# Residual adds behind four norms split between GpSimd and VectorE

**Trace summary.** The page is one execution under the profiler, slowest core; times in us unless marked ns, Lnnn a source line. Parts: engine busy times, 40 slices in busy tenths (PEclk is TensorE's granted clock), DMA queues, the critical chain, the costliest instruction groups (busy, mean ns, idle before and its releaser), DMA issues. The chain is left out here.

```text
span 3193.0 us, 35353 instructions
## 1 busy us (share of the span) xinstructions
PE 2872.2 (90%) x13108; PEld 2335.5 (73%) x13108; DVE 1673.5 (52%) x2675; ACT 1055.9 (33%) x1565; POOL 147.9 (5%) x136
## 2 busy tenths in 40 slices
PE   3979997999999788898889999878799888999999
PEld 3855586999999677677658888555455677888887
DVE  7757777645646444344244444433499734344443
ACT  3324434221312423223242233443455322232222
POOL 0000000000000000000000000000176000000000
PEclk7989998999999888778799999876799988999999
DMA  5210041323223101001013223111122212222222
GB/s 212 99 46 1 1 152 66 124 101 118 105 105 121 43 27 34 22 25 40 27 53 99 99 93 98 64 42 33 34 69 66 66 64 66 93 98 92 97 92 93
DMA packets 68002, 237.97 MB, mean 75 GB/s; under 512 B 7680, under 2 KB 8192, under 8 KB 67776
## 3 DMA queue, kind: packets, MB, share of 16 engines
q1 hardware_dynamic: 64224, 229.23, 21.3%
q10 hardware_dynamic: 3680, 7.42, 0.8%
HBM read 234.52 MB, written 2.10 MB: 74 GB/s over the span
## 5 line engine op out<-in xcount | busy, mean ns | idle before, releaser
L428 PE MATMUL DP<-HH,WL 128*128 128x512 f32 (+1 forms) x1920 | 737.1, 384 | 89.6 <-DVE HL L581 53.6
L429 PE MATMUL DP<-HH,WH 128*128 128x512 f32 (+1 forms) x1920 | 714.5, 372 | 0.0
L430 PE MATMUL DP<-HL,WH 128*128 128x512 f32 (+1 forms) x1920 | 714.4, 372 | 0.0
L421 DVE TENSOR_TENSOR WL<-RAW,WH 128x1024 fp32r<-128x1024 f32 x327 | 402.2, 1231 | 332.5 <-ACT WH L412 321.7
L412 ACT ACTIVATE WH<-RAW 128x1024 fp32r<-128x1024 f32 x327 | 343.8, 1052 | 486.7 <-PE DP L430 414.7
L428 PE MATMUL DP<-A,WL 128*128 128x384 f32 (+1 forms) x1296 | 476.1, 367 | 21.7 <-DVE A L2246 11.1
L428 PEld LDWEIGHTS DP<-HH,WL 128*128 128x128 f32 x1920 | 368.4, 192 | 163.7 <-issue 63.3
L430 PE MATMUL DP<-A,WH 128*128 128x384 f32 (+1 forms) x1296 | 471.3, 364 | 0.0
L429 PE MATMUL DP<-A,WH 128*128 128x384 f32 (+1 forms) x1296 | 471.2, 364 | 0.0
L429 PEld LDWEIGHTS DP<-HH,WH 128*128 128x128 f32 x1920 | 368.6, 192 | 53.4 <-issue 9.9
L430 PEld LDWEIGHTS DP<-HL,WH 128*128 128x128 f32 x1920 | 367.8, 192 | 46.3
(11 more groups left out here) (321 smaller groups left out, 3372.8 us busy)
## 6 DMA issues: line engine op xcount, KB each, us to landing
RAW<-in_stream SPq DMA_DIRECT2D x423, 512.0 KB, 3.3
MATS<-in_ssm ACTq DMA_DIRECT2D x16, 256.0 KB, 2.6
X<-in_x SPq DMA_DIRECT2D x8, 384.0 KB, 9.9
BW<-in_rel ACTq DMA_DIRECT2D x4, 512.0 KB, 3.5
out<-X SPq DMA_DIRECT2D x8, 256.0 KB, 2.5
COND<-in_cond SPq DMA_DIRECT2D x1, 1024.0 KB, 4.8
CONST<-in_const SPq DMA_DIRECT2D x1, 256.0 KB, 5.0
COS<-in_rope SPq DMA_DIRECT2D x1, 256.0 KB, 11.8
```

Source lines behind the costliest of these rows:

```text
L421: dve.tensor_tensor(WL[:, w, :], RAW[:, nxt.u % RING, :], WH[:, w, :].bitcast(F32), ALU.subtract).then_inc(raw_done[nxt.u % RING], 1)
L428: pe.matmul(out, al, bh, start=first, stop=False)
L429: pe.matmul(out, ah, bh, start=False, stop=False)
L430: return pe.matmul(out, ah, bl, start=False, stop=last)
```

**Starting point.**

- median of three runs: 3192.03 us (3191.3 to 3195.34)
- profiled execution, its own time: 3194.8 us
- its span, first to last instruction: 3193.0 us
- granted TensorE clock, mean: 0.92 of full speed
- TensorE busy: 2872.2 us, 90%
- VectorE busy: 1673.5 us, 52%
- ScalarE busy: 1055.9 us, 33%
- GpSimd busy: 147.9 us, 5%

**Task.**

```python
def rms_norm(x, gain):
    xf = x.astype(jnp.float32)
    y = xf * lax.rsqrt(jnp.mean(xf * xf, axis=-1, keepdims=True) + NORM_EPS)
    return (y * gain.astype(jnp.float32)).astype(x.dtype)

def modulate(x, gain, shift, scale):
    return rms_norm(x, gain) * (1 + scale) + shift
...
        x_lat = x_lat + m_lat[2] * rms_norm(y_lat, g_post_mix[i])
        f_lat = channel_mlp(modulate(x_lat, g_pre_mlp[i], m_lat[3], m_lat[4]), w_mlp_in[i], w_mlp_out[i])
        x_lat = x_lat + m_lat[5] * rms_norm(f_lat, g_post_mlp[i])
```

**Change tried.** In all four residuals the add of the even blocks of features (k = 0, 2, 4, 6) leaves VectorE and goes to GpSimd, in a new function `residual_even`; VectorE keeps the odd ones. The finished even blocks are counted on a semaphore of their own, `norm_x_even`, and ScalarE waits for one or the other by the block's parity. GpSimd's program gets the four calls at the places that keep it in step with its clears of `Y`.

```diff
-                elif kind == "sum" and step in ("term", "x"):
-                    count += parts if step == "term" else KT
+                elif kind == "sum" and step in ("term", "x", "x_even"):
+                    count += parts if step == "term" else KT // 2
...
-                if k >= 1:
+                if k >= 1 and k % 2 == 0:
                     norm_wait(dve, nm, "term", np_ * k)
                     dve.tensor_tensor(X[:, k - 1, 0:tokens], X[:, k - 1, 0:tokens], Y[:, k - 1, 0:tokens],
                                       ALU.add).then_inc(sem("norm_x"), 1)
+
+        def residual_even(pool, nm, tokens):
+
+            np_ = len(parts_of(tokens))
+            for k in range(0, KT, 2):
+                norm_wait(pool, nm, "term", np_ * (k + 1))
+                pool.tensor_tensor(X[:, k, 0:tokens], X[:, k, 0:tokens], Y[:, k, 0:tokens], ALU.add).then_inc(sem("norm_x_even"), 1)
+
+        def residual_wait(e, nm, k):
+
+            norm_wait(e, nm, "x" if k % 2 else "x_even", k // 2 + 1)
...
-            norm_wait(pool, "post0", "x", KT)
+            residual_even(pool, "post0", T)
+            norm_wait(pool, "post0", "x", KT // 2)
+            norm_wait(pool, "post0", "x_even", KT // 2)
             for k in range(KT):
                 pool.memset(Y[:, k, :], 0.0).then_inc(sem("y_zero"), 1)
 
-            norm_wait(pool, "post2", "x", KT)
+            residual_even(pool, "post1", T)
+            residual_even(pool, "post2", LAT)
+            norm_wait(pool, "post2", "x", KT // 2)
+            norm_wait(pool, "post2", "x_even", KT // 2)
             for k in range(KT):
                 pool.memset(Y[:, k, 0:LAT], 0.0).then_inc(sem("y_zero"), 1)
 
 
+            residual_even(pool, "post3", LAT)
...
             for k in range(KT):
-                norm_wait(act, "post0", "x", k + 1)
+                residual_wait(act, "post0", k)
                 norm_square(act, "pre1", Xk(T), T, k)
```

More of the change, by code:

```diff
@@ L1344, in _ @@
             for k in range(KT):
-                norm_wait(act, "post1", "x", k + 1)
+                residual_wait(act, "post1", k)
                 norm_square(act, "pre2", Xk(T), T, k)
@@ L1443, in _ @@
             for k in range(KT):
-                norm_wait(act, "post2", "x", k + 1)
+                residual_wait(act, "post2", k)
                 norm_square(act, "pre3", Xk(LAT), LAT, k)
@@ L1470, in _ @@
             for k in range(KT):
-                norm_wait(act, "post3", "x", k + 1)
+                residual_wait(act, "post3", k)
                 norm_square(act, "mix", Xk(LAT), LAT, k)
```

**Forecast.** TensorE is busiest overall, but VectorE bounds the residuals, with slack only in post3. Standstills net of saved adds give +2.5, +3.0, +1.9 and +0.8, so 3192.0 + 8.2 = 3200.2 us, range 3194 to 3208.

**Outcome.** The edit hardly moved the run time (+0.28%).

The changed kernel took 3200.3 us (median of 16 runs, 3196.45 to 3206.32), the kernel before 3191.4 us in the same comparison (16 runs, 3189.64 to 3195.35). The ratio is 1.0028, 95% interval 1.0021 to 1.0036. The profiled execution of the change took 3205.4 us by its own time, with a span of 3203.6 us. It is among the four slowest of the sixteen, so the spans differ by 10.6 us where the medians differ by 8.9.

The account below looks back on a forecast made before the run.

Parts of the forecast that it names:

- Who sets the pace: In post0, post1 and post2 VectorE alone sets the pace without slack, 15.5 us in post0; TensorE and ScalarE wait.
- the bound: Lower bound without any standstill: TensorE's sums become the limit, -1.7 us in post0 and post1 each, altogether -3.9.
- The standstill: In the residuals each GpSimd add stops VectorE's instructions with two SBUF inputs, 1.6 us for 768 elements, 1.07 for 512.
- the open step: Terms (SCALAR_TENSOR_TENSOR) assumed to stand still beside GpSimd's adds as two-input adds do; no row showed one.
- The tail: Behind post0's last X block 2.45 us instead of 2.94, so net +2.5 of 3.0; post1 gives nothing back.
- The slack of post3: TensorE at its lower clock holds post3's last square, giving VectorE 1.08 us of slack, so +0.8 instead of +1.9.
- The sum: Over the four residuals +2.5, +3.0, +1.9 and +0.8, together 8.2 us.
- a loss in a stage without a residual: Sign of a wrong prediction: a gain or loss that appears in a stage without a residual.
- no standstill for terms: Rival in the residuals: terms do not take turns with GpSimd's adds; 3188.1 us, -0.12%; chance 0.12.
- The whole instruction: Rival: VectorE stands still as long as GpSimd's whole instruction, with hand-overs; 3203.8 to 3208 us; chance 0.20.
- The clock: Rival: sparser X blocks keep TensorE at its lower clock through the sums, another 16 us, 3216; chance 0.04.
- Absorbed: Rival: the weight stream or a later wait hides the change; 3192 us; chance 0.04.

Follow-up runs that it names:

- x1: Changed kernel with the post-norms' root TR written to PSUM, so terms have one input there: 3190.7 us, ratio 0.9996 to the kernel before.
- x9: Kernel before plus an unused GpSimd add of two different tiles, Y and TR, behind each even term: 3218.0 us, ratio 1.0076.
- x6: Kernel before plus idle matmuls on TensorE in the gaps ahead of the sums, nothing else: 3188.3 us, ratio 0.9985.
- x10: Changed kernel plus idle matmuls on TensorE in the gaps ahead of the sums, TR in SBUF: 3199.3 us, ratio 1.0018 to the kernel before.
- x8: Kernel before plus an unused one-input GpSimd multiplication of a tile by 1.0 behind each even term: 3200.4 us, ratio 1.0023.
- x7: Kernel before plus three GpSimd memsets, which only write, behind each even term: 3192.0 us, ratio 0.9996.

**Why the prediction was right.**

The forecast was 3200.2 us with a sum of +8.2; the median is 3200.3, +8.9 on the kernel before in the same comparison. The agreement to a tenth is luck, since the rest of the program moves the total by more. The steps, one by one:

- **Who sets the pace.** VectorE without a gap, TensorE and ScalarE behind it: right, the stretches went into the logs. x1 shows the other side, that the slack below is small: TensorE's sums at the lower clock stop the gain at 3.3 us, where I had 3.9 as the bound, though it falls otherwise on the stages (2.40 and 0.89 in post0 and post1, where I had 1.7 each).
- **The standstill**, 1.6 and 1.07 us estimated from the rows of two-input adds at 512 elements. A term shows 1.55 and 1.04 (x9: 1.555 and 1.03). Taking the terms to behave as the adds was the open step, and x1 and x9 bear it out. Net of the add saved, X came 2.86 and 1.77 us later where 3.0 and 1.9 were forecast.
- **The tail.** Post0 gave back 0.42 us (2.86 less 2.44; forecast 0.5), post1 nothing, as forecast. Post2 gave back 0.17 us, which I had set at nothing: its last square and sum stand alone now as in post0.
- **The slack of post3.** Forecast 1.08, found 1.77 - 0.72 = 1.05. x6 and x10 confirm that it was TensorE at its lower clock: with full clock it is gone.
- **The sum.** +2.5, +3.0, +1.9 and +0.8 were forecast, +2.44, +2.87, +1.60 and +0.72 measured: 7.6 and not 8.2. Two terms outside the stages were not in the sum: the 1.4 us more behind pre1, and 1.1 us less behind mix's norm, where the 31st matmul starts 13.61 us behind the log instead of 14.75. The prediction had named a loss in a stage without a residual as a sign of being wrong; the 1.4 us are such a loss, a small one, and lie in TensorE's clock. All together are 7.9 of the 8.9 us; the last microsecond of the medians isn't placed.

The rivals: **no standstill for terms** fell with the maximum of L617. **The whole instruction** fell too: GpSimd's add of 768 takes 2.23 to 2.46 us beside VectorE's two-input instructions and 1.81 let alone (x1; 1.27 at the least with 512), and VectorE lost 1.55 and 1.04, not the 1.84 or 2.2. That contrast is small; x8's is not. Its GpSimd instruction takes at least 2.56 us, and even if it had first waited for one of VectorE's (0.95 at the longest), 1.6 us would be left, against 0.57 lost. The Trainium skill, SBUF — State Buffer, section "SBUF: two separate sides", holds the port to be locked for a whole instruction and only against GpSimd instructions that read SBUF. The second half agrees with x7, and its condition of two inputs in SBUF agrees with x1; the first doesn't agree in size, above all not in x8. **The clock**: in post0's stretch it fell from 0.78 to 0.72, too little to matter; the four sums of one block still take 1.56 us at the end. What the clock did cost, 1.4 us, lies behind pre1. **Absorbed** fell with the stage table.

The two stretches, before and then after:

```profile
500.70:516.20 15.50, 10.30 (x24) 5.00 (x24) 15.49 (x24) 5.88 (x7) 0.00 (x0) 0.78 0.00 1
```

```profile
500.80:519.10 18.30, 12.52 (x27) 6.41 (x28) 18.27 (x20) 5.90 (x7) 9.60 (x4) 0.72 0.00 0
```

**What to carry to other kernels.**

Before work goes from VectorE to an idle GpSimd, compare what VectorE is spared with what GpSimd's instruction makes it stand still, here 0.87 us against 1.55: if both read SBUF with two inputs, the move loses, whatever the shares of busy time say. If one input of VectorE's instructions can be had from PSUM, the standstill of these goes away (that of the adds that stay does not), and the move can be made to pay. And then look at once for the next limit: here it was TensorE's clock. The root in PSUM with GpSimd's adds gave nothing that the total can tell, the idle matmuls alone 0.15%, and both together 0.35%.

**What I had not expected of the hardware.**

- An add of a tile to itself holds VectorE up for less (1.21 and 0.80 us) than one of two tiles (1.555 and 1.03), and a one-input instruction for 0.57 and 0.37 us although it runs longest. The standstill follows the inputs that GpSimd reads, not how long it runs. Why one tile twice is cheaper isn't settled.
- A few idle matmuls in the gaps of two layers shortened the kernel before by 5.3 us, only 1.0 us of it in the residuals themselves; their profile shows 4.1 us more in the first matmuls behind pre2 and mix.
- Single profiles of nearly the same program differ by several microseconds in parts far from any edit (the column "rest": 3116.4 to 3136.0). The stage rows repeat to some 0.02 us, and it was they that decided every question here.
